# Seven-product Silu input of a third branch, and other orders of small work in three stages of a decoder trunk

### Which function is being tuned?

```python
# two layers; D = 2048, E = 1024; h is (tokens, 2048)
xn = rms_norm(h, norm_g)
a_in, a_b, a_c, a_z, b_in, b_z, c_val, c_gate, c_z, gates = split(xn @ w_in)
y_a = a_b * causal_dwconv(a_c * a_in, conv_a_w) * silu(a_z)                # 3 taps
y_b = pool_linear(trailing_means(b_in) - b_in) * pool_scale * silu(b_z)
v   = causal_dwconv(c_val * sigmoid(c_gate), conv_c_w) + conv_c_b          # 31 taps
y_c = silu(layer_norm(v, ln_c_g, ln_c_b)) * silu(c_z)
up     = einsum("bsne,ned->bsnd", stack([y_a, y_b, y_c], 2), w_branch_out)
merged = sum_over_branches(sigmoid(gates) * up)
h = h + merged @ w_o
h = h + sigmoid(h @ w_ple_gate) * (p @ w_ple_proj)                         # embedding stage
# after two layers: rms_norm(h, final_norm_g)
```

### What does the change do?

`cz` becomes four blocks of seven products: the weight and output sums on VectorE and the copies on ScalarE come with them, and the Silu of the normalized convolution (`cs`) is done in pairs inside the third and fourth block and inside the first two merge gates of branch C. `proj` and `pp` take a fixed bank where one is named: in the first layer's embedding stage the gates alternate between banks 0 and 3 and the small products use bank 6, placed at steps 4 and 12 of the next gate's projection instead of at 8 and behind it; ScalarE does the parts of the next layer ahead of the sigmoid, and the running sum's split (`hi`, `lo`) comes after the loop. In the last layer squares come ahead of sigmoids on ScalarE, and their column sums one step later on TensorE, except at the end. In branch A the weight sums of `ab` come ahead of the gated convolution, with the taps distributed otherwise.

```diff
--- before.py
+++ after.py
@@ -31,7 +31,7 @@
 
 
     def __init__(self, lo, n, nt):
-        assert lo + n * nt == TL and n <= 512
+        assert lo + n * nt <= TL and n <= 512
         self.lo, self.n, self.nt = lo, n, nt
 
 
@@ -86,6 +86,7 @@
     SEVEN += [("mg", _l, 0, q, hp) for q in range(4) for hp in range(2)]
     SEVEN += [("bz", _l, j) for j in range(4)]
     SEVEN += [("mg", _l, 1, q, hp) for q in range(4) for hp in range(2)]
+    SEVEN += [("cz", _l, j) for j in range(4)]
     SEVEN += [("mg", _l, 2, q, hp) for q in range(4) for hp in range(2)]
     SEVEN += [("wo", _l, q) for q in range(8)]
 
@@ -334,9 +335,9 @@
                     W.wait_ge(ring_in[s], *name)
                 return ring[:, s, 2 * c + k // 8, k % 8, :]
 
-            def proj(group, block, c, src, src_ready, R, by, between={}):
-
-                b = bank_of[group] = take(R.nt)
+            def proj(group, block, c, src, src_ready, R, by, between={}, at=None):
+
+                b = bank_of[group] = take(R.nt, at)
                 claim(b, R.nt, by)
                 for k in range(16):
                     if k in between:
@@ -462,14 +463,12 @@
                         mm = sum_parts(b, 0, ones[:, :], half(slot[:, 5, :], i - 14)[:, lo:lo + R.n], False, i == 15)
                     mm_done.then_inc(mm, "ns", t)
 
-                take(3, 3)
-                take(2, 6)
-                proj(("ng", 0), ("g", l, 0), 0, acc, (act_out, "xg"), R, (dve_out, "ngo", 0))
+                proj(("ng", 0), ("g", l, 0), 0, acc, (act_out, "xg"), R, (dve_out, "ngo", 0), at=3)
                 stat(0, 6)
                 stat(1, 7)
-                proj(("ng", 1), ("g", l, 0), 1, acc, None, R, (dve_out, "ngo", 1), {5: lambda: stat(2, 6)})
-                proj(("ng", 2), ("g", l, 1), 0, acc, None, R, (dve_out, "ngo", 2))
-                proj(("ng", 3), ("g", l, 1), 1, acc, None, R, (dve_out, "ngo", 3))
+                proj(("ng", 1), ("g", l, 0), 1, acc, None, R, (dve_out, "ngo", 1), {5: lambda: stat(2, 6)}, at=0)
+                proj(("ng", 2), ("g", l, 1), 0, acc, None, R, (dve_out, "ngo", 2), at=3)
+                proj(("ng", 3), ("g", l, 1), 1, acc, None, R, (dve_out, "ngo", 3), at=0)
 
             for l in range(DEPTH):
                 R_in, R_out = R_L[l]
@@ -534,7 +533,7 @@
                         new_left_by["pw", l, j] = ("mm", "pw", l, u)
                 merge(1)
 
-                two_chunks("cz", 0, R_out, act_out)
+                gate_seven(("cz", l, 0), l)
                 b = bank_of["mu", l] = take(R_out.nt)
                 claim(b, R_out.nt, (dve_out, "mu", l))
                 for k in range(8):
@@ -557,7 +556,7 @@
                         mm = sum_parts(b, t, ones[:, :], sq[:, lo:lo + R_out.n], k == 0, k == 7)
                 mm_done.then_inc(mm, "var", l)
                 for j in range(1, 4):
-                    two_chunks("cz", j, R_out, act_out)
+                    gate_seven(("cz", l, j), l)
                 merge(2)
 
                 def as_name(i, k):
@@ -574,12 +573,12 @@
                     claim(gF, 2, (act_out, "fin_ln", 1))
                     busy.update((gF, gF + 1))
 
-                def pp(oc, lo, n, nt, *name):
+                def pp(oc, lo, n, nt, at, *name):
                     q = oc // 2
                     s = place["pp", l, q]
                     W.wait_ge(side_in[s], "pp", l, q)
                     W.wait_ge(p_in, l)
-                    b = bank_of[name] = take(nt)
+                    b = bank_of[name] = take(nt, at)
                     claim(b, nt, (dve_out, "pt", *name[1:]))
                     for k in range(2):
                         for t in range(nt):
@@ -588,16 +587,16 @@
                     new_left_by["pp", l, q] = ("mm", *name)
 
                 if not last:
-                    def pp_half(oc, i):
-                        pp(oc, i * Th, Th // 2, 2, "pp", l, oc, i)
+                    def pp_half(oc, i, at=6):
+                        pp(oc, i * Th, Th // 2, 2, at, "pp", l, oc, i)
 
                     for oc in range(16):
-                        between = {8: lambda: pp_half(oc - 1, 0)} if oc else {}
-                        proj(("pg", l, oc), ("pg", l, oc // 2), oc % 2, xn, (act_out, "xh", l), R_out, (act_out, "pg", l, oc), between)
+                        between = {}
                         if oc:
-                            pp_half(oc - 1, 1)
+                            between = {4: lambda: pp_half(oc - 1, 0), 12: lambda: pp_half(oc - 1, 1)}
+                        proj(("pg", l, oc), ("pg", l, oc // 2), oc % 2, xn, (act_out, "xh", l), R_out, (act_out, "pg", l, oc), between, 3 * (oc % 2))
                     pp_half(15, 0)
-                    pp_half(15, 1)
+                    pp_half(15, 1, 0)
                     continue
 
                 def square_sum(kk):
@@ -619,23 +618,23 @@
                 for oc in range(LAST[0]):
                     proj(("pg", l, oc), ("pg", l, oc // 2), oc % 2, xn, (act_out, "xh", l), R_out, (act_out, "pg", l, oc))
                     if oc:
-                        pp(oc - 1, 0, 512, 2, "pp", l, oc - 1)
-                    if oc >= 2:
-                        square_sum(oc - 2)
+                        pp(oc - 1, 0, 512, 2, None, "pp", l, oc - 1)
+                    if oc >= 3:
+                        square_sum(oc - 3)
                 for i, (oc, t) in enumerate(ENDS):
-                    R_t = Rng(LO, 512, 2)
-                    R_t.lo, R_t.nt = LO + t * 512, 1
-                    proj(("pg", l, oc, t), ("pg", l, oc // 2), oc % 2, xn, (act_out, "xh", l), R_t, (act_out, "pg", l, oc, t))
+                    proj(("pg", l, oc, t), ("pg", l, oc // 2), oc % 2, xn, (act_out, "xh", l), Rng(LO + t * 512, 512, 1), (act_out, "pg", l, oc, t))
                     if i == 0:
-                        pp(oc - 1, 0, 512, 2, "pp", l, oc - 1)
-                        square_sum(oc - 2)
+                        pp(oc - 1, 0, 512, 2, None, "pp", l, oc - 1)
                     else:
-                        pp(ENDS[i - 1][0], ENDS[i - 1][1] * 512, 512, 1, "pp", l, *ENDS[i - 1])
-                    if i == 1:
-                        square_sum(LAST[0] - 1)
-                    elif i >= 2:
-                        end_sum(i - 2)
-                pp(15, 512, 512, 1, "pp", l, 15, 1)
+                        pp(ENDS[i - 1][0], ENDS[i - 1][1] * 512, 512, 1, None, "pp", l, *ENDS[i - 1])
+                    if i < 3:
+                        square_sum(LAST[0] - 3 + i)
+                    else:
+                        if i < 7:
+                            end_sum(i - 3)
+                        if i >= 6:
+                            end_sum(i - 2)
+                pp(15, 512, 512, 1, None, "pp", l, 15, 1)
                 end_sum(10)
                 end_sum(11)
 
@@ -733,7 +732,7 @@
                     W.wait_ge(st_done, blk, 7)
                     act_out.then_inc(sc.activation(out=two(rows[1][:, 0:Th]), in_=Wr, func=func), "eW", blk)
 
-                def merge_gates(b, q):
+                def merge_gates(b, q, between=None, later=lambda: None):
                     def free(i):
                         if q:
                             W.wait_ge(dve_out, "ma" if b else "mp", l, b, 4 * q + i - 4)
@@ -743,8 +742,13 @@
                             W.wait_ge(dve_out, "yb", l, b, 7)
 
                     g0, g1 = ("mg", l, b, q, 0), ("mg", l, b, q, 1)
-                    seven(g0, trows(0), AF.Sigmoid, free)
-                    seven(g1, trows(2), AF.Sigmoid, lambda i: free(2 + i), lambda: second(g0, 0, AF.Sigmoid))
+                    seven(g0, trows(0), AF.Sigmoid, free, between)
+
+                    def first_done():
+                        second(g0, 0, AF.Sigmoid)
+                        later()
+
+                    seven(g1, trows(2), AF.Sigmoid, lambda i: free(2 + i), first_done)
                     second(g1, 2, AF.Sigmoid)
 
                 if l == 0:
@@ -788,14 +792,18 @@
                 for q in range(4):
                     merge_gates(1, q)
 
-                def cz(u):
-                    if u >= 4:
-                        W.wait_ge(dve_out, "yb", l, 2, u - 4)
-                    else:
-                        W.wait_ge(dve_out, "ma", l, 1, 12 + u)
-                    if u in (2, 3):
-                        W.wait_ge(mm_done, "var", l)
-                    evict(tiles(TF(u % 4), R_out), R_out, ("cz", l, u), AF.Silu, "cz", l, u)
+                def cz(j, between=None):
+                    def free(i):
+                        u = 2 * j + i
+                        if u >= 4:
+                            W.wait_ge(dve_out, "yb", l, 2, u - 4)
+                        else:
+                            W.wait_ge(dve_out, "ma", l, 1, 12 + u)
+                        if u in (2, 3):
+                            W.wait_ge(mm_done, "var", l)
+
+                    seven(("cz", l, j), trows(2 * j % 4), AF.Silu, free, between)
+                    second(("cz", l, j), 2 * j % 4, AF.Silu)
 
```

(110 more changed lines are left out.)

### What did one profiled run look like?

One profiled execution on the slowest core, in us unless ns is written; L12 is line 12 of the kernel. 1 busy time (PEld: TensorE's weight loads), 2 busy tenths in 40 slices (PEclk: granted clock), 3 DMA queues, 4 the chain that ended last, 5 costly groups with the idle time before them and its releaser, 6 DMA issues.

```text
span 2573.6 us, 42987 instructions; the slowest of 8 cores (2568.3 to 2573.6 us)
## 1 busy us (share of the span) xinstructions
PE 2452.0 (95%) x17980; PEld 1751.9 (68%) x17980; DVE 1731.8 (67%) x1836; ACT 609.1 (24%) x804; POOL 109.2 (4%) x208
## 2 busy tenths in 40 slices
PE   5999999999999999999889999999999999999994
PEld 2666778776777687886556677777677756778532
DVE  5798888887785635642348978888878745465335
ACT  3101112222212332222330022222122233213212
POOL 0000000000000000000000000000000000000000
PEclk8999999999999999999999999999999999999998
DMA  8433434443344344765433434444444434467433
GB/s 194 78 71 66 82 67 83 83 86 71 69 80 83 66 83 82 177 135 107 115 92 68 80 66 83 83 83 83 77 80 83 83 68 80 85 149 163 82 56 131
DMA packets 52315, 234.85 MB, mean 91 GB/s; under 512 B 5152, under 2 KB 20512, under 8 KB 29856
## 3 DMA queue, kind: packets, MB, share of 16 engines
q0 software_dynamic: 29632, 188.77, 40.5%
q1 hardware_dynamic: 21440, 41.87, 4.9%
q10 hardware_dynamic: 1056, 1.48, 0.2%
HBM read 403.83 MB, written 17.04 MB: 164 GB/s over the span
## 4 chain that ended last, share of the span: by engine, by line
PE 86%; DVE 8%; issue 3%; ACT 2%; DMA 1%; DVEq 0%; ACTq 0%; SPq 0%
PE psa L382 41%; PE psa L349 28%; PE psa L496 13%; DVE big L1051 3%; PE psa L354 1%; DVE Tt L940 1%; PE psa L436 1%; DVE big L940 1%; DMA big<-xT 1%; DVE xn L1022 1%; PE psa L586 1%; ACT acc L864 0%; DVE Tt L1219 0%; ACT big L874 0%; DVE big L954 0%
## 5 line engine op out<-in xcount | busy, mean ns | idle before, releaser
L349 PE MATMUL psa<-xn,ring 128*128 128x352 bf16 (+6 forms) x5376 | 872.0, 322 | 17.0 <-ACT big L656 12.6
L349 PEld LDWEIGHTS psa<-xn,ring 128*128 128x128 bf16 x5376 | 522.1, 97 | 354.7 <-issue 22.3
L1051 DVE SCALAR_TENSOR_TENSOR big<-big,par_s 128x1056 f32<-128x1056 bf16 (+1 forms) x480 | 623.8, 1300 | 12.5
L940 DVE TENSOR_TENSOR Tt<-psa,Tt 128x528 f32<-128x528 f32 (+6 forms) x240 | 209.9, 879 | 336.8 <-ACT psa L659 149.2
L382 PE MATMUL psa<-big 128*128 128x264 bf16 (+1 forms) x2816 | 331.3, 277 | 18.2 <-DVE Tt L940 18.2
L496 PE MATMUL psa<-yb,ring 128*128 128x352 bf16 (+1 forms) x1920 | 343.4, 339 | 0.0
L382 PE MATMUL psa<-big,ring 128*128 128x264 bf16 (+1 forms) x2816 | 340.7, 274 | 0.0
L659 ACT ACTIVATE psa<-psa 128x528 f32<-128x528 f32 (+1 forms) x264 | 155.6, 589 | 727.2 <-PE psa L382 727.2
L382 PEld LDWEIGHTS psa<-big 128*128 128x128 bf16 x2816 | 276.6, 99 | 60.0 <-issue 20.4
L382 PEld LDWEIGHTS psa<-big,ring 128*128 128x128 bf16 x2816 | 275.1, 98 | 37.0
L496 PEld LDWEIGHTS psa<-yb,ring 128*128 128x128 bf16 x1920 | 186.5, 97 | 149.5
(11 more groups left out here) (112 smaller groups left out, 1493.6 us busy)
## 6 DMA issues: line engine op xcount, KB each, us to landing
ring<-w_in POOLq DMA_DIRECT2D x118, 1024.0 KB, 9.0
ring<-w_branch_out POOLq DMA_DIRECT2D x24, 1024.0 KB, 9.0
ring<-w_o POOLq DMA_DIRECT2D x16, 1024.0 KB, 11.9
ring<-w_ple_gate POOLq DMA_DIRECT2D x16, 1024.0 KB, 9.1
big<-xT SPq DMA_DIRECT2D x10, 724.0 KB, 15.3
h_keep<-big SPq DMA_DIRECT2D x8, 528.0 KB, 3.6
big<-h_keep SPq DMA_DIRECT2D x8, 512.0 KB, 15.5
outT<-big SPq DMA_DIRECT2D x16, 256.0 KB, 2.9
```

The source lines that it names most:

```text
L349: mm = te.matmul(out=psa[:, b + t, 0:R.n], lhsT=lhsT, rhs=src[:, k, lo:lo + R.n], start=(k == 0), stop=(k == 15))
L940: dve_out.then_inc(v.tensor_tensor(out=out, in0=in0, in1=in1, op=op), *name)
L1051: ins = v.scalar_tensor_tensor(out=d if k < 30 else V(i)[:, LO:TL], in0=src, scalar=w, in1=d, op0=ALU.mult, op1=ALU.add)
```

### How long did it take before?

| | |
|---|---|
| median of 3 runs | 2573.62 us |
| the profiled execution: its own time, span of its slowest core | 2575.39 us, 2573.6 us |
| TensorE, VectorE, ScalarE busy | 95%, 67%, 24% |
| spans of the 8 cores | 2568.3 to 2573.6 us |
| z input of branch C, first layer | 836.9 to 901.8 us of the span |
| embedding stage of the first layer | 1161.6 to 1320.3 us |
| embedding stage of the last layer, with the final norm | 2398.3 to 2573.6 us |
| Silu over 1056 columns on ScalarE; load of a function table | 1.26 us; 1.28 us |

### Did it help?

Change in run time: -2.5%.

| | before | after |
|---|---|---|
| median of all runs | 2574.7 us | 2527.99 us |
| ratio | | 0.975, 95% interval 0.9728 to 0.9772 |
| profiled execution: its own time, span of its slowest core | 2575.39, 2573.6 us | 2510.5, 2508.9 us |
| TensorE, VectorE, ScalarE busy | 95%, 67%, 24% | 97%, 70%, 25% |

The ratio is taken over undisturbed runs, while the median of after also holds two runs in which one die was slowed; an undisturbed run takes about 2510 us.

What follows compares the result with a forecast made beforehand. TensorE, busy for 95% of the span, was taken to set the end; 2573.6 - 14 - 26 - 15 + 1 = 2519.6 us, put at 2524 us for missed small waits, range 2508 to 2548 us.

Steps and rivals of the forecast that it cites:

- Embedding of the first layer: First layer's embedding loop and next layer's first product: waits for a sigmoid behind two ScalarE operations go, 19 + 7, 26 us gained.
- Branch A: Seven-product blocks, both layers: of 18.9 us waiting for VectorE's sums, 14 us go with weight sums ahead of the gated convolution.
- Embedding of the last layer: Last layer's embedding stage: 15.7 us of waits for late squares and smaller ones; VectorE's output rows hold the tail; 15 us gained.
- Z input of branch C: Four blocks for eight chunks save 7 us per layer; 7.5 us of waits for ScalarE eat it: 1 us worse over both.
- The allowance for missed small waits: Whole kernel: such counts miss small waits, so the likeliest time was put at 2524 us instead of the summed 2519.6 us.

### Why was the prediction right in time and partly wrong in its reasons?

The prediction gave 2524 us with a range of 2508 to 2548 us, from a sum of 2519.6 us; the kernel took about 2510 us, 2.5% less than before, which lies just inside the range. Its chances were 0.55 for a change within 2% and 0.43 for more than 2% faster, and the second came. The main cause of the outcome is the one that it named: TensorE, which sets the end, lost its waits in three stages. By the traces these gave 28.5 us (embedding of the first layer), 24.0 us (branch A, both layers) and 16.3 us (embedding of the last layer), and the new seven-product blocks cost 4.2 us: 64.6 of the 64.7 us between the spans. Putting parts back bore each out: with branch A's taps spread as before the span was 15.2 us longer, with its weight sums at their old place 9.3 us, with the old banks and places of small products in the first layer's embedding stage 14.3 us, with the old order in the last layer's 14.5 us; without the blocks it was 4.9 us shorter.

That the total came out inside the range is not a sign that each term was right: branch A gave 10 us more than forecast, the blocks cost 3 us more, and the reason given for the largest term was wrong, so that its right size is in part luck.

**Embedding of the first layer: forecast 26 us, found 28.5 us; the size right, the mechanism wrong.** The prediction put the 1.4 us lost in each chunk down to a sigmoid that stands behind two other operations of ScalarE. ScalarE was idle for 6.4 us when the chunk ended and began the sigmoid at once. Timeline of the kernel before (start us, us, what; in brackets the idle time before and who ended it; L656 is the sigmoid that empties the banks, L349 the next chunk):

```profile
1213.99 1.05 ACT L656 ACTIVATE big<-psa 128x1056 f32<-128x1056 f32 x1 [6.44 <-PE psa L349]
...
1215.30 3.77 PE L349 MATMUL psa<-xn,ring 128*128 128x352 bf16 x24 [0.95 <-ACT big L656]
```

TensorE waited because the next chunk was given banks 0 to 2, the banks of the chunk just finished, whose eviction takes 1.05 us. With ScalarE's new order but the old banks and the old places of the small products the chunk still took 9.13 us (9.52 before, 8.12 after), with a wait of 0.84 or 0.95 us for that eviction. The size came right all the same, since the prediction counted the whole difference between a chunk and its matmuls as gain, whatever had caused it. (Two of its figures are rounded loosely: 2 x 3.7 + 8 x 0.11 is 8.3 us, and the 8.1 us comes from the measured 3.62 us; 14 x 1.4 us is 19.6 us.)

The order is needed for another reason: the three banks of each of two gates leave two for the small products, so the second small product waits for the multiply of the first, and that multiply stands on VectorE behind a sum that needs a square, which ScalarE does only after a sigmoid. With the fixed banks, the old order and the old places TensorE waited 5 us in 14 chunks, 70.3 us in all, and the kernel took 2608.77 us. All parts give 26.9 us together up to the next layer's first product; the order alone gave 11.1 us, mostly the wait at the end of the stage. The other 1.6 us of the 28.5 us are clock, which the prediction left out: behind the wait of 8.8 us the granted clock was 0.50, and the next layer's first 48 matmuls took 8.99 us, after the change 7.38 us.

**Branch A: forecast 14 us, found 24 us; the term that was mis-sized most.** The row read was 18.9 us of waits of the seven products for VectorE, and it was taken for waits for weight and output sums. Two things were missed. First, what ended the waits was VectorE's multiply that reads a projected chunk out of PSUM and so frees its banks: with the weight sums put ahead but eleven taps still before the multiply, the sums were ready at 195 us and TensorE started at 202.35 us, 0.26 us after that multiply, and the kernel took 2525.91 us. Second, the long wait of each layer's first block was followed by a slower clock, which no wait shows. Windows of the kernel before, at this place (stretch and its length in us; busy us and instructions of TensorE, its weight loads, VectorE, ScalarE, GpSimd; granted clock; DMA share; GB/s):

```profile
200.00:204.00 4.00, 1.86 (x9) 1.31 (x10) 3.86 (x5) 0.00 (x0) 0.00 (x0) 0.58 0.92 190
204.00:208.00 4.00, 4.00 (x23) 2.76 (x21) 3.86 (x6) 0.61 (x1) 0.00 (x0) 0.57 0.02 4
208.00:212.00 4.00, 4.00 (x38) 3.46 (x36) 0.07 (x1) 1.21 (x2) 0.00 (x0) 1.00 0.00 0
```

Behind 5.2 us without a matmul the granted clock is 0.57, and 23 matmuls fit where 38 do later. The 208 matmuls from there on took 26.20 us, the same 208 of the next block 23.62 us: 2.6 us lost, and 25.31 - 22.92 = 2.4 us in the last layer. The waits fell from 18.9 to 0.7 us; with 5.0 us of slow clock that makes 23.2 of the 24 us. Both parts of the edit were needed: fewer taps alone removed the long wait but left 1.2 us in each block (2519.56 us), since the weight sums still delayed the multiply.

**Embedding of the last layer: forecast 15 us, found 16.3 us, right.** TensorE waited for squares that ScalarE did only after a sigmoid that itself needs the chunk TensorE is working on. With the squares first the 22.0 us of these waits shrank to 6.8 us, all behind the last product; with the old order put back they were 15.7 and 6.3 us again, and 15.5 of the 16.3 us were lost.

**Z input of branch C: forecast 1 us worse in both layers together, found 4.2 us worse; the direction right, the size small.** The waits for ScalarE's copies came as forecast: 7.5 us a layer were expected, and 7.1 us of idle time were found in the first layer, with 3.9 us in the third block (2.4 us behind Ln and Exp, 1.5 us behind a table load and the first pair of Silu), and 2.6 us in the second merge gate behind a table load and a pair of Silu. What came out small is the saving of TensorE, forecast at 7 us in each layer: its busy time fell by 4.6 us in the first layer (90.2 to 85.6 us) and by 5.5 us in the last (86.9 to 81.4 us). In the first layer 1.6 us of this is the clock: behind a wait of 2.56 us it fell to 0.50, and sixteen matmuls took 3.56 us instead of 1.96 us. In the last layer the clock stayed at 1.00; there the eight direct chunks took 55.4 us and not 57.7 us, so that four blocks save 6.4 us. About 1 us in each layer is not traced to single matmuls. With the z input projected directly the kernel took 2505.62 us, span 2504.0 us.

**The allowance for missed small waits** moved the forecast from 2519.6 to 2524 us, away from the measured time. What had been left out of the count, the slow clock behind waits, was a further gain.

The Trainium skill, "TensorE: Matmul & The Clock Gate", section "Part 1: The HAM clock gate", says that a gate passes four or all eight of eight clock pulses, depending on how busy the array has been, so that the engine runs at 1.2 or 2.4 GHz. This case's trace agrees: the windows right behind such waits go down to a granted clock of 0.50, those in which TensorE had long been busy show 1.00.

The Trainium skill, "Perfetto Trace Analysis", section "Matmuls", advises that independent groups rotate through different PSUM banks so that the evacuation of one overlaps the matmuls of the next. The trace agrees: all gates but the first took banks 0 to 2 before; with gates alternating between banks 0 to 2 and 3 to 5 the chunk fell from 9.52 to 8.12 us.

Open stays how much a copy of ScalarE placed ahead of the Silu pairs would give back in branch C; it was not tried. Nor does a run tell what the new places of the small products do by themselves.

### What carries over to other kernels?

Before a wait is priced, look at who was idle ahead of its releaser: an engine that was idle and began at once is not late, and the cause is then what it frees (here the banks just written, which were chosen again for the next chunk). A faster block that needs another engine between its products is worth its saved matmuls only if nothing long stands in that engine's queue there. Fixed banks and the order of the other engines go together: the new order with the old banks gave 11.1 of 26.9 us, and the fixed banks with the old order made the kernel 98 us slower than both together.

### What was not expected of the hardware?

Some waits of TensorE cost more than their own length, since the clock had fallen behind them. After waits of 5.2 us, 4.12 us and about 5.3 us the granted clock was 0.50 to 0.61 in the following windows, and in the kernel before the work done there took 2.6 and 2.4 us longer on the slowest core. That is a part of why it was the slowest: behind the same wait of 5.2 us, 32 matmuls took 6.34 us on the two cores with the longest span (2573.6 us) and 5.37 to 5.65 us on the other six, and 3.76 us at full clock. In the kernel with fixed banks, the old order and the old places this made 25.6 us of its loss. Waits of 0.84 to 0.95 us in every chunk left the clock at 1.00 (window of the kernel before, embedding stage):

```profile
1260.00:1300.00 40.00, 35.65 (x238) 22.38 (x236) 14.99 (x16) 12.65 (x13) 1.58 (x3) 1.00 0.49 125
```

Waits of about 2.5 us went either way, even in one execution of one program. In the changed kernel the third z block of the first layer waits 2.39 us on every core; the sixteen matmuls behind it took 3.16 to 3.57 us on seven cores and 1.96 us on the slowest one, where the clock fell only behind the 2.56 us of the second merge gate. The same wait on core 0 and on core 4:

```profile
862.09 3.35 PE L383 MATMUL psa<-big 128*128 128x264 bf16 x16 [2.39 <-ACT psa L658]
```

```profile
863.93 1.96 PE L383 MATMUL psa<-big 128*128 128x264 bf16 x16 [2.39 <-ACT psa L658]
```

So the length of a wait alone does not say whether the clock falls behind it. With the old banks in the first layer's embedding stage it fell to 0.50 behind waits of only 0.84 and 1.77 us with 1.06 us of matmuls between them. A table load of ScalarE took 1.28 us each time.
